# Three attentions in pairs of heads, with a feature-major result

## The edit

Heads are taken in pairs: 16 steps of two heads per attention.

- Keys and tokens of the first block lie in one run with the 16 meta rows in front, so that the scores of FOX and MLA are one run of `16 + (qt + 1) * 128` columns (two matmuls of 264 for the last tile). Keys are cut in blocks of 128 from there, `qt + 2` of them; rows past the end are zeros in probabilities and values.
- MLA's mask matmul goes. Four rows more of `mqT` and `mkT`, read from a small input `chunk_rows`, add the mask inside the score matmul. FOX keeps its causal matmul.
- The scale goes into the queries where they are copied, and the maximum is negated by the reduction itself.
- GQA's keys are cut in two halves of 384: one on rows 0 to 63, one on rows 64 to 127, with the queries on both. A head's scores are two matmuls of 64 rows instead of two of 128 padded ones.
- In the value product the values are the weights (64 columns) and the transposed probabilities move (128 columns). The two heads of a pair write partitions 0 to 63 and 64 to 127. The result is feature-major.
- Gate and division become one factor: GpSimd multiplies the gate by the inverse sums (`att_pool`, FOX and MLA), TensorE turns that by the identity into the same layout, ScalarE copies it to SBUF, and VectorE multiplies the two. GQA takes the inverse sums alone as weights.
- The result goes to `mixT` and `mixT2` directly; the transposes and copies of OUT1 and OUT2 go.
- GpSimd clears more: the last value block and `prob` in PROJ1; `mv`'s last block and `mprob` in MLAPREP, where it also loads the mask rows; the clearing of `gqT` in PROJ2 goes.

TensorE, FOX, last query tile: one head before, and one pair now (scores of a pair, transposes of the pair before it, values and factor of the one before that).

The core of the diff:

```diff
+                        if G >= 1:
+                            pe.wait_ge(sem("probs_ready"), 2 * (G - 1) + r + 1)
+                        s = att_scores(kind, qt, r)
+                        if kind == "gqa":
+                            for half in range(2):
+                                rows = (half * 64, half * 64 + 64)
+                                mm = pe.matmul(s[:, half * 384:half * 384 + 384], gqT[rows[0]:rows[1], h, q0:q0 + P],
+                                               gkD[rows[0]:rows[1], h // 4, :], start=True, stop=True)
                         else:
-                            mm = pe.matmul(o, gqT[:, h, q0:q0 + P], T("gkT", k0, n), start=True, stop=True)
-                        if kind != "gqa" and k0 == 0:
-                            mm = pe.matmul(score[:, q0:q0 + P], C("ident"),
-                                           C("causal" if kind == "fox" else "chunkmask"), start=False, stop=True)
+                            for lo, hi in ((0, 264), (264, 528)) if qt == 3 else ((0, n),):
+                                mm = pe.matmul(s[:, lo:hi], q[:, h, q0:q0 + P], k[:, h, lo:hi], start=True,
+                                               stop=(kind == "mla" or hi < n))
+                            if kind == "fox":
+                                mm = pe.matmul(s[:, n - P:n], C("ident"), C("causal"), start=False, stop=True)
...
-                        mm = pe.matmul(bank(ob, h * 64, 64), probT[0:n, g % 2, c * P:c * P + P], v,
-                                       start=(b == 0), stop=(b == len(keys) - 1))
-                    mm.then_inc(sem("head_done"), 1)
+                    for c in range(nk):
+                        for r in range(2):
...
+                            pe.matmul(bank(7, 0, P, (64 * r, 64 * r + 64)), v,
+                                      probTs[kind][:, G % 2, r, c * P:c * P + P], start=(c == 0), stop=(c == nk - 1))
+                    pe.wait_ge(sem("rinv_ready" if kind == "gqa" else "scaled_ready"), G + 1)
+                    for r in range(2):
+                        m = 2 * p + r
+                        lhs = rinv[:, m:m + 1].broadcast_to([P, 64]) if kind == "gqa" else \
+                            scaled[:, G % 2, r * 64:r * 64 + 64]
+                        mm = pe.matmul(bank(7, P, P, (64 * r, 64 * r + 64)), lhs, C("ident"), start=True, stop=True)
+                    mm.then_inc(sem("pair_done"), 1)
...
+                    act.wait_ge(sem("pair_done"), G + 1)
...
+                    act.activation(factor[:, G % 2, :], bank(7, P, P), ACT.Copy).then_inc(sem("factor_out"), 1)
...
+                        dve.wait_ge(sem("factor_out"), G + 1)
+                        dve.tensor_tensor(dest[:, p % 4, p // 4 * P:p // 4 * P + P], bank(7, 0, P),
+                                          factor[:, G % 2, :], ALU.mult).then_inc(sem("pair_out"), 1)
...
+                        dve.tensor_reduce(nbias[:, m:m + 1], att_scores(kind, qt, r), AX, ALU.max, negate=True)\
+                            .then_inc(sem("max_ready"), 1)
...
+                pool.tensor_tensor(scaled[:, G % 2, :].rearrange("p (r n) -> p r n", r=2),
+                                   gate[:, p // 4, p % 4 * P:p % 4 * P + P].rearrange("p (r n) -> p r n", r=2),
+                                   bc(rinv[:, 2 * p:2 * p + 2], 64), ALU.mult).then_inc(sem("scaled_ready"), 1)
...
-            for k in range(8):
-                for t in range(4):
-                    mm = pe.transpose(bank(k, t * P, P), mixR[:, t, k * P:k * P + P], ident)
-                mm.then_inc(sem("mix_turned"), 1)
...
-            for k in range(4):
-                for t in range(4):
-                    mm = pe.transpose(bank(k, t * P, P), mixG[:, t, k * P:k * P + P], ident)
-            mm.then_inc(stage("mix2_turned"), 1)
...
+            for t in range(2, 6):
+                b = t % 2
+                dve.wait_ge(sem("qk_turned"), t + 1)
+                for lo in (0, 64):
+                    ins = dve.tensor_scalar(gqT[lo:lo + 64, 4:8, (t - 2) * P:(t - 1) * P],
+                                            bank(2 + b, 0, 512, (64, 128)).rearrange("p (j t) -> p j t", j=4),
+                                            GQA_SCALE, None, ALU.mult)
+                ins.then_inc(sem("heads_ready"), 1)
...
+            pool.memset(mv[:, 4, :], 0.0).then_inc(sem("rows_cleared"), 1)
+            pool.wait_ge(sem("rows_cleared"), 3)
             pool.memset(T("mqT", 0, 8 * 512, (QK, P)), 0.0)
-            pool.memset(T("mkT", 0, 8 * 528, (QK, P)), 0.0)
+            pool.memset(T("mkT", 0, 8 * 528, (QK, P)), 0.0).then_inc(sem("rows_cleared"), 1)
+            pool.wait_ge(sem("rows_cleared"), 4)
+            pool.dma_start(mqT[QK:QK + 4, :, :], rep(w["chunk_rows"][:, 0:SEQ], 8)).then_inc(sem("side_rows"), 16)
+            pool.dma_start(mkT[QK:QK + 4, :, :], rep(w["chunk_rows"][:, SEQ:2 * SEQ + META], 8))\
+                .then_inc(sem("side_rows"), 16)
+            pool.memset(T("mprob"), 0.0)
```

More of the change, by code:

```diff
@@ L65 @@
     ("cum", 528, PROJ1, FOX), ("fox_cum", 528, PROJ1, PROJ1), ("fgate", 4 * 512, PROJ1, FOX), ("mgate", 4 * 512, PROJ1, MLA),
-    ("cqkv", 5 * 424, PROJ1, MLAPREP), ("mixR", 4 * D, FOX, OUT1),
-    ("prob", 2 * 768, FOX, GQA), ("probT", 2 * 768, FOX, GQA),
-    ("cqT", 2 * 512, MLAPREP, MLAPREP), ("ckvT", 528, MLAPREP, MLAPREP), ("krT", 528, MLAPREP, MLAPREP),
+    ("cqkv", 5 * 424, PROJ1, MLAPREP), ("mixT", 8 * SEQ, FOX, OUT1),
+    ("prob", 4 * 640, PROJ1, FOX), ("probT", 4 * 640, FOX, FOX), ("mprob", 4 * 640, MLAPREP, MLA),
+    ("mprobT", 4 * 640, MLA, MLA), ("gprob", 4 * 768, GQA, GQA), ("gprobT", 4 * 768, GQA, GQA), ("scaled", 256, FOX, MLA), ("factor", 256, FOX, GQA),
+    ("qrot", 3 * 512, PROJ2, PROJ2),
+    ("cqT", 2 * 528, MLAPREP, MLAPREP), ("ckvT", 528, MLAPREP, MLAPREP), ("krT", 528, MLAPREP, MLAPREP),
     ("qrow", 4 * 768, MLAPREP, MLAPREP), ("rtmp", 2 * 512, MLAPREP, MLAPREP), ("krow", 5 * 32, MLAPREP, MLAPREP),
     ("mqT", 8 * 512, MLAPREP, MLA), ("mkT", 8 * 528, MLAPREP, MLA), ("mv", 5 * 512, MLAPREP, MLA),
-    ("mixT", 8 * SEQ, OUT1, OUT1), ("xres", 4 * D, OUT1, MOD), ("norm_post", D, OUT1, OUT1),
+    ("xres", 4 * D, OUT1, MOD), ("norm_post", D, OUT1, OUT1),
     ("ytmp", 2 * D, OUT1, OUT1),
@@ L80 @@
     ("wal", TOK2, PROJ2, RWKV), ("gl", TOK2, PROJ2, RWPOST),
-    ("mixG", 4 * 512, GQA, OUT2),
+    ("mixT2", 4 * 512, GQA, OUT2),
     ("kkT", 4 * TOK2, RWKV, RWKV), ("lora", 2 * 512, RWKV, RWKV), ("gateup", 512, RWKV, RWPOST),
@@ L2115, in constants, with chunk_rows @@
     return np.concatenate([c[n] for n in CONST], 1)
+def chunk_rows():
+    import numpy as np
+    rows = np.zeros((4, SEQ + SEQ + META), np.float32)
+    for i in range(4):
+        rows[i, 0:SEQ] = np.where(np.arange(SEQ) // CH == 2 * i, NEG, 0)
+        rows[i, SEQ + META:] = np.arange(SEQ) // CH == 2 * i + 1
+    return rows
 def vectors(a):
```

363 lines of the change are left out of this document (191 added, 172 removed).

## The program it belongs to

```python
def _block_sweep(q, k, v, scale, key_end, mask_and_bias):
    for q0 in range(0, L, Q_BLOCK):
        kend = key_end(q0)
        s = jnp.einsum('bqhd,bkhd->bhqk', q[:, q0:q0 + Q_BLOCK], k[:, :kend]) * scale
        s = mask_and_bias(s, q0, kend)
        p = jax.nn.softmax(s, axis=-1)
        outs.append(jnp.einsum('bhqk,bkhd->bqhd', p, v[:, :kend]))
...
fox = _block_sweep(fq, fk, fv, FOX_HEAD_DIM ** -0.5, ..., fox_mask_bias)
fox = fox.reshape(B, L, FOX_WIDTH) * jax.nn.silu(f_gate)
mla = _block_sweep(q, k, mv, MLA_QK_DIM ** -0.5, ..., mla_mask)
mla = mla.reshape(B, L, MLA_WIDTH) * jax.nn.silu(m_gate)
y = jnp.concatenate([fox, mla], axis=-1) @ w_out
...
s = jnp.einsum('bqkgd,bskd->bkgqs', qg, k) * ATT_SCALE      # GQA
o = jnp.einsum('bkgqs,bskd->bqkgd', jax.nn.softmax(s, axis=-1), v)
```

## Where the time went without the edit

| | |
|---|---|
| median of 3 runs | 1996.11 us (1970.07 to 1997.77) |
| the profiled execution | 1990.84 us, span 1989.0 us |
| PE busy | 1675.5 us (84%), 17863 instructions |
| DVE busy | 688.3 us (35%) |
| ACT busy | 431.9 us (22%) |
| POOL busy | 143.3 us (7%) |
| DMA | 278.38 MB, mean 140 GB/s |

### One profiled run, no edit

The page is one execution under the profiler, slowest core; times in us unless marked ns, Lnnn a source line. Parts: engine busy times, 40 slices in busy tenths (PEclk is TensorE's granted clock), DMA queues, the critical chain, the costliest instruction groups (busy, mean ns, idle before and its releaser), DMA issues. The chain is left out here.

```text
span 1989.0 us, 39391 instructions
## 1 busy us (share of the span) xinstructions
PE 1675.5 (84%) x17863; PEld 1055.4 (53%) x17863; DVE 688.3 (35%) x1251; ACT 431.9 (22%) x913; POOL 143.3 (7%) x151
## 2 busy tenths in 40 slices
PE   6999998799939998995777887677359999999994
PEld 3447587487425554783777777543334444344431
DVE  1111034425050461555344444422641222312225
ACT  2021123322020002431444544210111100010001
POOL 2000001000001111002222332000000000000000
PEclk9999959859969998996999999989579999999997
DMA  6463500100321112000000000042019999999991
GB/s 242 149 232 134 188 1 1 64 0 1 116 84 44 64 43 85 1 1 16 4 5 4 5 4 5 3 190 85 2 38 428 426 425 414 414 401 402 411 401 64
DMA packets 48150, 278.38 MB, mean 140 GB/s; under 512 B 3592, under 2 KB 6920, under 8 KB 35056
## 3 DMA queue, kind: packets, MB, share of 16 engines
q1 hardware_dynamic: 45440, 262.87, 33.0%
q10 hardware_dynamic: 1296, 8.45, 1.0%
q0 software_dynamic: 1248, 4.54, 0.7%
HBM read 271.65 MB, written 4.19 MB: 139 GB/s over the span
## 5 line engine op out<-in xcount | busy, mean ns | idle before, releaser
L875 PE MATMUL PS<-arena 64*64 64x64 f32 x10368 | 228.9, 223 | 58.0 <-issue 28.9
L875 PEld LDWEIGHTS PS<-arena 64*64 64x64 f32 x10368 | 212.7, 137 | 72.1 <-issue 40.4
L1050 PE MATMUL PS<-ring,arena 128*64 128x512 f32 x288 | 128.3, 595 | 1.1 <-DVE arena L1925 1.1
L465 PE MATMUL PS<-arena 128*128 128x64 f32 (+1 forms) x832 | 128.7, 297 | 0.0
L1052 PE MATMUL PS<-ring,arena 128*64 128x512 f32 x288 | 128.6, 595 | 0.0
L611 PE MATMUL PS<-arena,ring 128*128 128x512 f32 (+1 forms) x368 | 127.4, 509 | 0.0
L465 PEld LDWEIGHTS PS<-arena 128*128 128x128 f32 (+1 forms) x832 | 121.5, 215 | 9.0
L499 DVE TENSOR_REDUCE arena<-PS 128x1 f32<-128x768 f32 (+4 forms) x96 | 63.2, 658 | 181.7 <-PE PS L430 67.7
L562 PE MATMUL PS<-ring,arena 128*128 128x512 f32 (+1 forms) x256 | 109.9, 588 | 2.5 <-ACTq L286 2.5
L649 ACT ACTIVATE arena<-PS 128x512 f32<-128x512 f32 (+5 forms) x80 | 37.1, 491 | 334.4 <-PE PS L611 113.0
L480 ACT ACTIVATE arena<-PS,arena 128x768 f32<-128x768 f32 (+4 forms) x96 | 63.4, 661 | 201.7 <-DVE arena L501 165.4
(11 more groups left out here) (331 smaller groups left out, 2673.7 us busy)
## 6 DMA issues: line engine op xcount, KB each, us to landing
ring<-exp_w_gate SPq DMA_DIRECT2D x18, 2048.0 KB, 14.4
ring<-exp_w_up SPq DMA_DIRECT2D x18, 2048.0 KB, 10.5
ring<-exp_w_down SPq DMA_DIRECT2D x18, 2048.0 KB, 15.3
arena<-exp_w_gate SPq DMA_DIRECT2D x14, 2048.0 KB, 15.7
arena<-exp_w_up SPq DMA_DIRECT2D x14, 2048.0 KB, 11.9
arena<-exp_w_down SPq DMA_DIRECT2D x14, 2048.0 KB, 16.4
ring<-w_ada SPq DMA_DIRECT2D x12, 2048.0 KB, 13.0
ring<-w_in SPq DMA_DIRECT2D x9, 2048.0 KB, 16.0
```

The lines of the kernel that those rows point to most:

```text
L465: mm = pe.matmul(bank(ob, h * 64, 64), probT[0:n, g % 2, c * P:c * P + P], v, start=(b == 0), stop=(b == len(keys) - 1))
L875: mm = pe.matmul(PS[o * 64:o * 64 + 64, lo:lo + 64], lhs(d, j, i), rhs(d, j, i), start=(n == 0 and (clear == "each" or clear == "bank" and ...
L1050: pe.matmul(bank(c, 0, 512, (0, 64)), x, unit(u)[:, k, c * 512:c * 512 + 512], start=(n == 0 and k == 0), stop=(n == 1 and k == 3))
```

## Forecast, written ahead of the run

TensorE bounds the attention stages, by its clock and by short operations. 1990.8 us less 112.3 (FOX, MLA, GQA) less 11.1 (OUT1, OUT2) plus 4.5 (MLAPREP, GQA's copies) is 1871.9, forecast 1872; range 1848 to 1935.

## Timing with the edit

Change in run time: -6.1%.

The changed kernel takes **1867.68 us** (median; 1864.47 to 1872.79), the kernel before, measured beside it, 1994.86 us (1970.07 to 1997.77). The ratio is 0.9391, 95% interval 0.9313 to 0.9469: **6.1% faster**. The forecast was 1872 with a range of 1848 to 1935. The profiled execution is the slowest of the four, 1872.79 us with a span of 1871.0.

What follows compares the result with a forecast made beforehand.

Steps and rivals of the forecast that it cites:

- other engines set the pace: Rival for FOX, MLA and GQA: GQA pairs wait for VectorE at 5.3 us, narrow tiles at 3.5; 1897 us, chance 0.10.
- Pairs: TensorE time per two heads: FOX 2.48 to 5.04 us, MLA 2.05 to 4.61, GQA 4.55.
- The 0.5 us for the changes between shapes: In each pair, TensorE's loss in going from one operation shape to the next: 0.5 us, ends 0.16 and 1.0.
- drains: Rival: changing tiling mode drains TensorE, 0.17 us exposed two or three times per pair; 1891 us, chance 0.07.
- Halves overlap: Value product and factor: matmuls on the two column halves overlap, so a chunk's two matmuls take 0.213 us.
- halves take turns: Rival: column halves don't overlap, 0.213 us more per chunk and factor, 54.6 us in all; 1926 us, chance 0.08.
- The clock: FOX, MLA and GQA: clock at 1.00 (2.4 GHz) from a few microseconds after each start.
- busy alone didn't raise the clock: Argument for the rival that FOX and MLA stay at 1.2 GHz up to the last query tile: 1941 us, chance 0.14.
- The 3 us for a start at 1.2 GHz: Added to each of FOX, MLA and GQA for starting at the low clock: 3 us a stage.
- Filling and draining: Start and end of each of FOX, MLA and GQA: 5 us added to the stage's pairs.
- OUT1, OUT2: Their transposes and copies go: 5.8 us gained in OUT1, 5.3 in OUT2.
- RWKV at zero: The RWKV stretch from the end of GQA to OUT2: forecast difference 0.

Runs made afterwards that it cites:

- x9: The changed kernel with one more VectorE reduction of 768 columns in every pair of GQA, ahead of the first maximum: 1874.64 us.
- x2: The changed kernel with the value product issued as all chunks of the even head first, then all of the odd head: 1897.38 us.
- x12: The changed kernel with twelve extra reductions ahead of the first maximum of FOX and MLA, and their value product cut into 64-column records: 1882.81 us.
- b0: The kernel before once more, unchanged: 1975.51 us median over ten executions.
- x4: The changed kernel with GpSimd's clearing of MLA's probability tile moved from MLAPREP into the middle of FOX: 1870.70 us.
- x10: The changed kernel with that clearing of MLA's probability tile moved into FOX, and two filling 512-column matmuls at the start of each attention: 1872.12 us.

## Looking back

### Why the prediction was right, step by step

- **TensorE sets the stages, before and after**: shown by the windows and by x9. The forecast took VectorE at 4.1 us a pair; it is 3.3, so the rival "other engines set the pace" didn't occur, though x9 shows that it was less than a microsecond away.
- **Pairs**: GQA 4.63 us against 4.55; a pair of FOX with three chunks 3.24 against 3.33. The 0.5 us for the changes between shapes was about right (4.63 less 4.05 of streaming is 0.58 in GQA); the rival "drains" isn't seen.
- **Halves overlap**: right, and x2 gives the least that it is worth. The rival "halves take turns" stood at +54.6 us; x2, by its order of issue, costs 26.5 in the three stages. That isn't the rival's full price, because a free half still runs ahead there, and a value record side by side takes 0.057 us, not 0.053.
- **The clock**: the forecast's full clock came true, and its step "busy alone didn't raise the clock" was read rightly as a doubt. Its reason, that the new order has no 64- and 16-column records, isn't borne out: x12 moves 64 columns in the value product and its clock comes back all the same. So the full clock came true without its cause being known. What the forecast also didn't see is that the low clock before wasn't a fixed cost: b0's FOX had next to none of it. The 3 us for a start at 1.2 GHz was too much for FOX in the profiled execution (1.00 throughout) and too little for GQA, whose first 9 us ran at 0.50.
- **Filling and draining**, 5 us a stage beside those 3: too much in FOX and MLA. Pairs of 60.1 and 53.2 plus 8 made 68.1 and 61.2; the stages took 62.5 and 57.4. At full clock a pair takes 2.37, 3.24, 4.10 and 4.97 us in FOX and some 2.0, 2.79, 3.66 and 4.53 in MLA, so the pairs come to 58.7 and 51.8. Start and end, with the clock, were thus 3.8 and 5.6 us instead of 8 each. These are the mis-sized terms: 6.6 of the 9 us lie there and 2.8 in the pairs.
- **OUT1, OUT2**: 5.7 and 4.6 us for 5.8 and 5.3. **MLAPREP**: +2.3 for +3.5, by the named cause, of which x4 removes 1.9. **GQA's copies**: +1.4 for +1.
- **RWKV at zero**: the step that failed in the profiled pair, by 14 us; it hid 9 us of better stages. By the means of all 14 profiles some 10 of the 14 are scatter.

So the 1872 came within 5 us of the median, with the attention stages 9 us better and RWKV worse than forecast: two errors that nearly cancelled in the profiled execution.

### What to carry to other kernels

When a stage's clock row is low behind a wait at its start, fill the hole with throw-away matmuls and measure that first. It brought 42 us here for three lines (20 against the quicker executions of the kernel before), and it separates what a rewrite wins in clock from what it wins in work. Look in the trace whether the matmuls really run in the hole: x10's didn't. Column halves and row halves of TensorE are worth using for heads of 64, with neighbouring instructions on different halves. And a difference between two profiles in code that nobody touched should be held against several other profiles before it gets a cause.

### What the runs showed that was not expected

- The same program's clock behind the same hole (about 1.8 us) recovers in one execution (FOX in b0) and stays at 1.2 GHz for 51 to 58 us in another (MLA and FOX in the first profile): 22 to 25 us a stage, and groups of total times 22 us apart.
- 64 moved columns behind 128 weight columns take 0.129 us at full clock; 64 moved columns behind 64 weight columns, on column halves in alternation, 0.031 (x12).
- A half of TensorE whose next instruction is ready runs ahead of the other half: in x2 a factor record issued behind 12 value records of the other half starts ahead of the last three of them.
- GpSimd's memset holds up VectorE's operations between SBUF tiles to its own end (2.27 us for 0.35), while VectorE's work out of PSUM in FOX lost nothing to the same memset (x4: a maximum over 400 columns takes 0.57 us under it and 0.57 behind it).
